# Prompt attention with transposes and values in groups of four key tiles across heads, taken in pairs, and score rows in a ring of 48 tiles

### What is the reference?

```python
def win_attend(q, q_pos, k, v, k_pos, rel_bias):
    dist = q_pos[:, None] - k_pos[None, :]
    valid = (dist >= 0) & (dist < WINDOW) & (k_pos[None, :] >= 0)
    bias = jnp.transpose(rel_bias_lookup(rel_bias, dist), (2, 3, 0, 1))
    s = jnp.einsum('btgrd,bkgd->bgrtk', q, k, preferred_element_type=jnp.float32) * SCALE + bias
    p = jax.nn.softmax(jnp.where(valid, s, NEG), axis=-1)
    return jnp.einsum('bgrtk,bkgd->btgrd', p.astype(v.dtype), v)
...
    o_att = (gates[:, :, 0, ..., None] * o_c + gates[:, :, 1, ..., None] * o_s
             + gates[:, :, 2, ..., None] * o_w).reshape(B, T, ATT_WIDTH)
```

### What was edited?

A turn now holds up to four key tiles that may come from several heads r of the same branch and query tile (`pieces`), where an item has three tiles or more. Two turns are taken together: TensorE's order is first turn, scores of both, second turn, then the values of the turn before and of the first. `S` is one row of 48 tiles per g, given out as a ring, with up to six items live; a plan works out where a row lies, which turn frees that place, when scores are made and when each exponential runs. Scores are still made in units of one item.

```diff
+RING_TILES = 48
+LIVE = 6
+PACE = 4.2
+class Plan:
...
+                if n >= 3:
+                    every = [(i, y) for i in four for y in range(n)]
+                    groups = [every[a:a + 4] for a in range(0, len(every), 4)]
+                else:
+                    groups = [[(i, y) for y in range(n)] for i in four]
...
+        for n, i in enumerate(self.soft_items):
+            w = self.tiles[i]
+            if pos + w > RING_TILES:
+                pos = 0
+            clash = [j for j in live if pos < self.place[j] + self.tiles[j] and self.place[j] < pos + w]
+            if n >= LIVE:
+                clash.append(self.soft_items[n - LIVE])
+            self.place[i], self.blocker[i] = pos, max((self.last_turn[j] for j in clash), default=-1)
...
+        tau, when = float(len(turn_of_step)), {}
+        for i, u in reversed(ordered):
+            tau = min(tau, step_of[self.first_turn[i]] - 1.0) - self.units[u][2] / PACE
+            when[u] = max(0, int(tau))
+        spot, placed = 0, []
+        for i, u in ordered:
+            n = max(when[u], spot)
+            while self.blocker[i] > leads[turn_of_step[n]]:
+                n += 1
...
+        for i in self.soft_items[1:]:
+            before = [k for k in range(self.first_turn[i]) if self.turns[k][0] == "unit"]
+            late = before[-1]
+            early = max(before[-2] if len(before) > 1 else late, min(late, self.scored_at[i] + 1))
+            early = early if self.turns[early][0] == "unit" else late
+            self.exps.setdefault(early, []).append((i, 0))
+            self.exps.setdefault(late, []).append((i, 1))
...
+    def pe_order(self):
+        steps, waiting = [], []
+        for one in self.cycles:
+            units = [k for k in one if self.turns[k][0] == "unit"]
+            if units:
+                steps.append(("turn", units[0]))
...
+                steps += [("scores", u) for k in one for u in self.scored[k]]
+                waiting.append(self.turns[units[0]][1])
+            held = []
+            if len(units) == 2:
+                steps.append(("turn", units[1]))
+                held = [self.turns[units[1]][1]]
+            steps += [("coef", k) for k in one if k not in units]
+            steps += [("values", x) for x in waiting]
+            waiting = held
+        return steps + [("values", x) for x in waiting]
...
-                def turn(k, u):
-                    i, k0, n = units[u]
-                    kind, q, r = items[i]
+                def turn(k, x):
                     for g in range(2):
                         bank_free(pe, k, g)
...
+                        at = 0
+                        for i, y0, n in pieces[x]:
+                            kind, q, r = items[i]
...
                             pe.wait_ge(s_exp, 2 * soft[i] + g + 1)
-                            base = 128 * (k0 - units[of_item[i][0]][1])
-                            for y in range(n):
-                                mm = pe.transpose(tbank(k, g)[:, y], S[:, slot(i), g, base + 128 * y:base + 128 * y + 128],
-                                                  t["ident"][:])
+                            for y in range(y0, y0 + n):
+                                mm = pe.transpose(tbank(k, g)[:, at], probs(i, g, y, 1), t["ident"][:])
+                                at += 1
                         mm.then_inc(s_t, 1)
...
                 for u in first:
                     scores(u)
-                behind = None
-                for k, (what, x) in enumerate(turns):
-                    if what == "unit":
-                        turn(k, x)
...
-                    if behind is not None:
-                        values(behind)
-                    behind = x if what == "unit" else None
-                    for u in scored[k]:
-                        scores(u)
+                for step in plan.pe_order():
+                    if step[0] == "turn":
+                        turn(step[1], turns[step[1]][1])
+                    elif step[0] == "coef":
+                        coef_rows(step[1], *turns[step[1]])
+                    elif step[0] == "scores":
+                        scores(step[1])
                     else:
...
+                        values(step[1])
...
-                        elif kind != "cmp" and soft[i] + 1 < len(soft):
-                            j = of_item[i].index(x)
-                            if j == 0:
-                                exp(soft_items[soft[i] + 1], 0)
-                            if j == min(1, len(of_item[i]) - 1):
-                                exp(soft_items[soft[i] + 1], 1)
...
+                        for i, g in plan.exps.get(k, []):
+                            exp(i, g)
...
-                    if u == mine[0] and soft[i] >= 3:
-                        dve.wait_ge(s_t, side0[turn_of["unit", of_item[soft_items[soft[i] - 3]][-1]]] + 2)
+                    if u == mine[0] and plan.blocker[i] >= 0:
+                        dve.wait_ge(s_t, side0[plan.blocker[i]] + 2)
...
-                for n, shape in (("S", [128, 3, 2, SEQ]), ("S_cmp", [128, 512]), ("mix_bias", [128, 2, NH, 256]),
-                                 ("chunk_max", [128, 3, 2, 8]), ("nmax", [128, 3, 2]), ("PT", [128, 3, 2, 512]),
+                for n, shape in (("S", [128, 2, 3, SEQ]), ("S_cmp", [128, 512]), ("mix_bias", [128, 2, NH, 256]),
+                                 ("chunk_max", [128, LIVE, 2, 8]), ("nmax", [128, LIVE, 2]), ("PT", [128, 3, 2, 512]),
```

More of the change, by code:

```diff
@@ L849 @@
 W_SHARE = [range(len(W_ITEMS) * q // NT, len(W_ITEMS) * (q + 1) // NT) for q in range(NT)]
[L852 to L891, removed]
@@ new lines, with __init__, turn @@
+RING_TILES = 48
+LIVE = 6
+PACE = 4.2
+class Plan:
+    def __init__(self):
+        items = [("cmp", 0, 0)]
+        for q in range(NT):
+            items += [("win", q, 0), ("win", q, 1)] + [("cmp", q + 1, 0)] * (q + 1 < NT) + [("win", q, 2), ("win", q, 3)]
+            items += [("sel", q, r) for r in range(4)]
+        self.items = items
+        self.at = at = {x: i for i, x in enumerate(items)}
+        self.first_key = [max(0, q - 4) if kind == "win" else 0 for kind, q, r in items]
+        self.tiles = [1 if kind == "cmp" else q + 1 - self.first_key[i] for i, (kind, q, r) in enumerate(items)]
+        self.units, self.of_item = [], []
+        for i, (kind, q, r) in enumerate(items):
+            n, parts = self.tiles[i], -(-self.tiles[i] // 4)
+            cuts = [n * p // parts for p in range(parts + 1)]
+            self.of_item.append(list(range(len(self.units), len(self.units) + parts)))
+            self.units += [(i, self.first_key[i] + cuts[p], cuts[p + 1] - cuts[p]) for p in range(parts)]
+        self.soft_items = [i for i, x in enumerate(items) if x[0] != "cmp"]
+        self.soft = {i: n for n, i in enumerate(self.soft_items)}
+        self.turns, self.pieces = [], []
+        def turn(pieces):
+            self.turns.append(("unit", len(self.pieces)))
+            self.pieces.append(pieces)
+        turn([(0, 0, 1)])
+        for q in range(NT):
+            for kind in ("win", "sel"):
+                four = [at[kind, q, r] for r in range(4)]
+                n = self.tiles[four[0]]
+                if n >= 3:
[3 more added lines that the diff above has]
+                    groups = [[(i, y) for y in range(n)] for i in four]
+                done = set()
+                for grp in groups:
+                    pieces = []
+                    for i in four:
+                        ys = [y for j, y in grp if j == i]
+                        if ys:
+                            pieces.append((i, ys[0], len(ys)))
+                        if ys and ys[-1] == n - 1:
+                            done.add(i)
+                    turn(pieces)
+                    ended = [i for i, y0, m in pieces if y0 + m == n]
+                    if kind == "win" and four[0] in ended and q:
+                        self.turns.append(("coef_sel", q - 1))
+                    if kind == "win" and four[1] in ended and q + 1 < NT:
+                        turn([(at["cmp", q + 1, 0], 0, 1)])
+                    if kind == "sel" and four[0] in ended:
+                        self.turns.append(("coef_win", q))
+        self.turns.append(("coef_sel", NT - 1))
+        self.turn_at = {x: k for k, (what, x) in enumerate(self.turns) if what == "unit"}
+        self.first_turn, self.last_turn = {}, {}
+        for k, (what, x) in enumerate(self.turns):
+            if what == "unit":
+                for i, y0, m in self.pieces[x]:
+                    self.first_turn.setdefault(i, k)
+                    self.last_turn[i] = k
+        self.place, self.blocker, live, pos = {}, {}, [], 0
+        for n, i in enumerate(self.soft_items):
[6 more added lines that the diff above has]
+            self.place[i], self.blocker[i] = pos, max((self.last_turn[j] for j in clash), default=-1)
+            live = [j for j in live if self.last_turn[j] > self.blocker[i]] + [i]
+            pos += w
```

(182 more changed lines are left out.)

26 lines of the change are left out of this document (9 added, 17 removed).

### What does the profiler show before the change?

The page is one execution under the profiler, slowest core; times in us unless marked ns, Lnnn a source line. Parts: engine busy times, 40 slices in busy tenths (PEclk is TensorE's granted clock), DMA queues, the critical chain, the costliest instruction groups (busy, mean ns, idle before and its releaser), DMA issues.

```text
span 4042.0 us, 63585 instructions
## 1 busy us (share of the span) xinstructions
PE 3717.7 (92%) x23087; PEld 3128.9 (77%) x23087; DVE 1559.7 (39%) x3862; ACT 942.5 (23%) x2029; POOL 923.6 (23%) x1155
## 2 busy tenths in 40 slices
PE   7999998665789999996799999999999999999998
PEld 6888887555467777774688888888888888888887
DVE  4344342011667666552232225322253222532224
ACT  1000000000357666662111012200122011221012
POOL 1000100222254333223121122212222212221122
PEclk9999999777799999997799999999999999999999
DMA  4101001987566443325455556455564555545553
GB/s 176 43 16 53 9 35 54 292 249 226 149 167 162 121 118 98 95 69 154 162 144 152 152 171 183 139 152 152 172 179 145 152 151 172 162 136 152 152 152 105
DMA packets 345517, 558.03 MB, mean 138 GB/s; under 512 B 36612, under 2 KB 123924, under 8 KB 344061
## 3 DMA queue, kind: packets, MB, share of 16 engines
q1 hardware_dynamic: 300966, 492.95, 41.9%
q10 hardware_dynamic: 36047, 34.62, 2.9%
q0 software_dynamic: 8224, 26.64, 2.1%
HBM read 480.30 MB, written 78.50 MB: 138 GB/s over the span
## 4 chain that ended last, share of the span: by engine, by line
PE 49%; DVE 1%; ACT 1%; POOL 0%; issue 0%; DMA 0%; SPq 0%; DVEq 0%; POOLq 0%
PE ps_ty L1784 20%; PE ps_tz L1784 14%; PE ps_tx L1784 14%; PE ps_a L1717 1%; POOL h L1894 0%; DVE h_sums L1950 0%; PE ps_a L1733 0%; DMA w_ring<-in_w_proj 0%; ACT h_square L1839 0%; ACT h_gained L1827 0%; ACT p_projected L1849 0%; DVE u L2021 0%; DVE p L2036 0%; DVE h_sums L1951 0%; DVE h L2011 0%
## 5 line engine op out<-in xcount | busy, mean ns | idle before, releaser
L319 PE MATMUL ps_z<-x_gained,w_in_sb 128*128 128x257 f32 x2816 | 619.5, 380 | 21.1 <-DVE x_gained L355 21.1
L319 PEld LDWEIGHTS ps_z<-x_gained,w_in_sb 128*128 128x128 f32 x2816 | 532.3, 189 | 102.7 <-issue 22.1
L1784 PE MATMUL ps_tx<-ff,w_ring 128*128 128x257 f32 x1280 | 305.1, 380 | 7.8 <-DVE ff L1932 7.8
L1784 PE MATMUL ps_ty<-h_sums,w_ring 128*128 128x257 f32 x1280 | 304.2, 379 | 0.2 <-issue 0.2
L1784 PE MATMUL ps_ty<-ff_sums,w_ring 128*128 128x257 f32 x1280 | 304.1, 379 | 0.0
L1784 PE MATMUL ps_tx<-h_gained,w_ring 128*128 128x257 f32 x1280 | 303.3, 379 | 0.0
L1113 ACT ACTIVATE PT_pr<-ps_p 128x384 f32<-128x384 f32 (+4 forms) x576 | 257.6, 496 | 184.8 <-PE ps_p L1060 166.6
L1894 POOL TENSOR_TENSOR h<-h,u 128x257 f32<-128x257 f32 x192 | 134.5, 701 | 697.1 <-DVE u L2021 305.5
L1784 PEld LDWEIGHTS ps_tx<-ff,w_ring 128*128 128x128 f32 x1280 | 242.6, 190 | 44.4 <-issue 8.2
L1815 ACT ACTIVATE ff<-ff 128x257 f32<-128x257 f32 x256 | 107.0, 418 | 702.9 <-DVE ff L1965 702.9
L1784 PEld LDWEIGHTS ps_ty<-h_sums,w_ring 128*128 128x128 f32 x1280 | 242.2, 189 | 36.7 <-issue 0.6
(11 more groups left out here) (300 smaller groups left out, 5572.5 us busy)
## 6 DMA issues: line engine op xcount, KB each, us to landing
w_ring<-scratch_w_sums SPq DMA_DIRECT2D x640, 256.0 KB, 2.6
w_ring<-in_w_tail SPq DMA_DIRECT2D x480, 256.0 KB, 2.6
w_blocks_pr<-in_w_tail SPq DMA_DIRECT2D x40, 1024.0 KB, 8.5
scratch_w_sums<-w_blocks_pr SPq DMA_DIRECT2D x40, 1024.0 KB, 5.3
pages<-in_cache_cmp SPq DMA_DIRECT2D x192, 128.0 KB, 3.4
pages<-in_cache_cmp ACTq DMA_DIRECT2D x192, 128.0 KB, 3.3
pages<-in_cache_cmp POOLq DMA_DIRECT2D x128, 128.0 KB, 3.9
w_in_sb<-in_w_in SPq DMA_DIRECT2D x22, 512.0 KB, 13.9
```

The lines of the kernel that those rows point to most:

```text
L319: mm = pe.matmul(o, wg[:, k] if name == "g" else win[:, m, k], aT[:, c % 2, k, h * HF:(h + 1) * HF], start=(k == 0), stop=(k == KT - 1))
L1784: mm = pe.matmul(bank[:, 0:HF], w[:, k], b, start=(name in ("P1", "P6", "P5") and k == 0), stop=(name in ("P2", "P4", "P3") and k == 3), s ...
```

### How long did it take before?

| what | value |
|---|---|
| time, median of 3 (lowest to highest) | 4045.22 us (4037.77 to 4045.23) |
| the profiled execution, span | 4042.0 us |
| TensorE matmuls busy over the span | 3717.7 us, 92% |
| VectorE, ScalarE, GpSimd busy | 1559.7, 942.5, 923.6 us |
| transposes of `S` (L1060): first and last start | 1054.5 and 1858.5 us |
| 1150 to 1200 us: TensorE, VectorE, ScalarE busy, granted clock | 47.09, 39.19, 33.12 us, 1.00 |
| 1200 to 1250 us, the same | 43.27, 32.40, 30.31 us, 0.93 |
| 1400 to 1500 us, the same | 97.05, 67.61, 66.31 us, 1.00 |
| 1700 to 1800 us, the same | 98.14, 53.02, 65.71 us, 1.00 |
| values (L1041) waiting for the compressed output (L1265), 1100 to 2000 us | 14.9 us, 10 times |

### What was expected?

TensorE was taken to bound the prompt attention, about 1055 to 1880 us. Saved gaps of 57 us less 17 us of new waits gave 40 us net, so 4003 us, 8 in 10 between 3968 and 4038.

### Faster or slower?

The kernel now needs 1.0% more time.

The kernel with the change took 4085.67 us (median of 4 runs, 4077.33 to 4090.18) against 4044.1 us before (4 runs). The ratio is 1.0102, with a 95% interval of 1.0086 to 1.0117: slower by about 41 us, where 40 us less was forecast.

The account below looks back on a forecast made before the run.

Parts of the forecast that it names:

- new waits: Prompt attention: late queries and selected-branch values waiting for the compressed output, 5 to 10 us each, 17 us in the net.
- The saving: TensorE, prompt attention: 864 stretches become about 464, taking about 55 us off idle for issue; 58 us by gaps around values.
- the fewer turns (288 to 232): Prompt attention: selected-branch turns fall from 160 to 141, window from 112 to 75, compressed stay 16; fewer stretches on TensorE.
- The exponentials: Prompt attention: an item's second exponential, 1.79 us for 1792 columns, always runs just before its first transpose; 5 to 10 us.
- the merged stretch of scores: TensorE, prompt attention: pairing makes one stretch of scores out of two, part of the cut of 400 stretches.
- The wait for the compressed output: Selected-branch values, 14.9 us of waiting before, have fewer turns between and wait 5 to 10 us more.
- The way to end slower that was named: Transpose banks and exponentials force over 0.5 us into each of 116 pairs, scores hit VectorE's outputs; near 4065 us; slower 0.10.
- the prediction's own price: TensorE: each stretch of matmuls has a fixed price of 0.17 us, beside 0.053 us for each value matmul.

### Why was the prediction wrong?

The forecast was a sum: 57 us saved by fewer and longer stretches of matmuls on TensorE, against 17 us of new waits (two terms of 5 to 10 us each). In the stage of the prompt attention the busy time of the matmuls, which takes in the short gaps between stretches, fell by 28.8 us (761.1 to 732.4), and their waits grew by 59.9 us (43.1 to 103.0). That makes 31.1 us more, and the stage took 31.2 us more. All terms were off.

**The saving was counted right and worth half.** The prediction took about 55 to 58 us, by the idle time that the weight loads put to issue. That idle time fell from 164.0 to 107.6 us, 56 us; but the matmuls got only 29 us of it. The two new waits named below did not hide the rest: with both of them mended, idle for issue was 61.6 us lower than before, the matmuls' waits only 6.6 us higher, and yet the kernel gained 26 us and the busy time of the matmuls fell by 37.6 us. So an estimate from the stages of these two kernels is that the longer stretches by themselves were worth 29 to 38 us. The prediction also credited the fewer turns (288 to 232) as well as the pairing. With groups across heads but one turn at a time, idle for issue stayed at 162.8 us, and at 146.0 with earlier exponentials; with pairs it was 107.6 and 87.4. So most of it came with the pairs.

**The exponentials were mis-sized, and their cause misread.** The prediction set 5 to 10 us for the exponential that runs in the turn just before an item's first transpose. Waits for exponentials rose from 6.5 to 32.8 us, by 26.3. The reason is that items were scored only two turns ahead, so that for 71 of the 126 items scored in the loop both exponentials, and not only the second, fell into the last turn before their first transpose. With the scores made one turn earlier and the second exponential left where it was, this wait was 5.5 us, and the kernel took 4039.4 us against 4043.7 for the kernel before. With both of them in one turn, but two turns ahead, there was no such wait at all.

**The score banks were missing from the sum.** This is the step that failed outright, and the largest. The prediction counted the merged stretch of scores only as a saved gap. Four banks hold two units of scores for two groups; 44 of 122 stretches hold three or more, and there TensorE stands until VectorE has read the first unit. Scores waited 48.3 us for VectorE's reads, against 0.4 before. With at most two units in a stretch, the rest after the first values, this fell to 12.2 us and the kernel took 4046.3 us against 4041.6 for the kernel before. How long VectorE takes counts as well: one wait of 3.72 us stood behind VectorE's three passes over the compressed scores. The Trainium skill, "PSUM — Partial Sum Buffer", Specifications (TRN2), gives eight banks of 2 KiB in each partition. The tiles of this kernel fill them: four for scores, two for transposes and two for outputs, so no further score bank was to be had.

**The wait for the compressed output went the other way.** The prediction added 5 to 10 us for values of the selected branch waiting until VectorE has taken the compressed output. That wait fell from 14.9 us to none. Values run up to a pair later than their transposes now, which leaves VectorE more time; that this is the reason was not tried.

**The way to end slower that was named** priced 75 us of waits against 57 us of saving and came to 4065 us. It named two transpose banks together with exponentials, and scores colliding with VectorE's outputs; the exponentials were part of it, but the waits of transposes for ScalarE's copies stayed small (3.3 us after, 3.7 before).

The main cause of the measured outcome is thus the schedule of scores and exponentials that came with the change, and not the pairing as such. It made two waits of about the same price: both exponentials of an item in the last turn before its first transpose (32.8 us), and more scores in a stretch than there are banks (48.3 us). Mending each alone brought the kernel from 1.0102 of the time before to 1.0006 and to 1.0013; mending both gave 4016.0 us, 0.9937 of it. Single fixes of 0.0096 and 0.0089 add up to 0.0185, and both together gave 0.0165, so the two are nearly separate. Without pairs the kernel was slower still: 4100.9 us with the late exponentials, 4058.4 us with earlier ones.

What stays open: how much of the idle time put to issue before transposes is a gap between stretches at all. In all transposes together it fell from 97.1 to 71.8 us without pairs, and from 74.7 to 45.9 with them, when nothing but the scores and exponentials came earlier; so a part of it goes with the waits for exponentials. What is left over from the fewer turns alone, 18 us less than before with one turn at a time and earlier exponentials, is near the 112 x 0.17 = 19 us that 56 turns fewer give by the prediction's own price. Why the kernel with one turn at a time and earlier exponentials is still 15 us slower than the one before was not separated: its matmuls waited 26.9 us for ScalarE's copies, 17.5 for coefficients and 14.9 for compressed probabilities, where the kernel before had 3.7, 11.1 and 3.6.

### What carries over to other kernels?

When stretches of one kind of work on an engine are merged to save its gaps, count what the merged stretch needs at once (banks to write, rows already exponentiated) against what there is; a gap of 0.17 us is soon outweighed by a wait of half a microsecond. Price such a gap at the matmuls and not at the weight loads, whose idle time the matmuls partly cover: 56 us there were worth 29 here. A wait near zero before the change says only that the old order hid it. When steps are moved, look at how many turns lie between the making of a row, each pass over it and its first use: one turn more between the scores and the first transpose made about 45 us here.

### What did the runs show of the hardware?

After two short waits of TensorE its granted clock fell. Stretches of the kernel after, around two exponentials of one item, 1.68 us each and back to back, for which the transposes waited (start and end; length and busy us of TensorE, its weight loads, VectorE, ScalarE, GpSimd; then clock, DMA share, GB/s):

```profile
1655.00:1658.00 3.00, 1.71 (x13) 0.97 (x11) 1.30 (x9) 3.00 (x5) 0.45 (x1) 1.00 0.00 0
1658.00:1660.00 2.00, 0.99 (x11) 0.64 (x11) 0.00 (x0) 2.00 (x4) 2.00 (x5) 1.00 0.00 0
1660.00:1662.00 2.00, 2.00 (x24) 2.00 (x22) 0.00 (x0) 0.36 (x1) 2.00 (x4) 0.54 0.00 0
1662.00:1664.00 2.00, 2.00 (x18) 1.67 (x14) 0.00 (x0) 0.14 (x1) 2.00 (x3) 0.61 0.00 0
1664.00:1670.00 6.00, 5.02 (x51) 3.78 (x51) 3.96 (x18) 2.17 (x5) 3.16 (x3) 1.00 0.01 3
...
1870.00:1875.00 5.00, 5.00 (x56) 4.20 (x58) 2.53 (x8) 1.98 (x4) 0.00 (x0) 1.00 0.02 5
```

After two waits of 1.29 and 1.00 us the granted clock was 0.54 and 0.61 for 4 us, close to the lower level of 1.2 GHz, though TensorE was fully busy there. The Trainium skill, "TensorE: Matmul & The Clock Gate", HAM oscillation — how this bites in real kernels, tells of a kernel that waits for a DMA between its bursts of matmuls, and whose next burst starts at half rate each time. The trace agrees in the fall to about half, here behind waits for ScalarE; but not every such pair of waits brought it: behind waits of 0.91 and 1.35 us at 1867.97 and 1869.95 us the clock stayed at 1.00.

The price over the stage was small. Count each stretch of 5 us by the share of the clock that it lacks: from 1300 us on that is 8.5 us after (to 1890 us), none in the kernel before (to 1860 us) and none in the kernel with earlier exponentials and at most two units of scores in a stretch (to 1820 us). From 1055 to 1300 us it went the other way, 15.9 us after against 21.5 before. So the mean clock of the stage was 0.97 in both.
